# Input norm of a hybrid decoder layer: weight row by matmuls, bias row by a load, and a wider lag in the v projection

### Which function is being tuned?

```python
def _layernorm(x, g, b):
    xf = x.astype(jnp.float32)
    mu = jnp.mean(xf, axis=-1, keepdims=True)
    var = jnp.mean(jnp.square(xf - mu), axis=-1, keepdims=True)
    return ((xf - mu) * lax.rsqrt(var + LN_EPS) * g.astype(jnp.float32) + b.astype(jnp.float32)).astype(x.dtype)
...
xp = _layernorm(jnp.concatenate([meta, x_prompt], axis=1), ln0_g, ln0_b)
xs = _layernorm(x_sample, ln0_g, ln0_b)
...
proj = x @ w_in                       # D_MODEL 2048 to 7168 columns
q, zf, v, g, gate_b, gate_c, xin = jnp.split(proj, cuts, axis=-1)
```

### What does the change do?

The bias row is no longer spread by matmuls: a transfer writes it to all 128 partitions, in the queue of the input tiles, behind the second one. The weight row goes first in ScalarE's queue; it is spread with a row of ones that GpSimd sets instead of one from the constants, and is copied out of PSUM in four pieces, each after its matmul. The products of the first two tiles are ordered weight 0, weight 1, bias 0, bias 1; the small vectors and their transpositions move behind them. ScalarE copies tile 0 before it takes up the norm of tile 2. All four units of v weights are issued at once. The second half of v follows the first by three tiles instead of two.

```diff
+V_LAG = 3
 def v_items():
     items = []
-    for t in range(NLN + 2):
+    for t in range(NLN + V_LAG):
         if t < NLN:
             items.append((t, 0))
-        if t >= 2:
-            items.append((t - 2, 1))
+        if t >= V_LAG:
+            items.append((t - V_LAG, 1))
     return items
...
-    return [n for n, (tile, half) in enumerate(V_ITEMS) if tile + 2 * half == t - 1]
+    return [n for n, (tile, half) in enumerate(V_ITEMS) if tile + V_LAG * half == t - 1]
...
# TensorE
-            e.wait_ge(ld_cst, 16)
-            e.wait_ge(ld_row, 32)
+            e.wait_ge(rows_one, 1)
+            e.wait_ge(ld_row, 16)
             for x in range(4):
-                ins = e.matmul(ps[:, 4 + x, :], lhsT=ones[0:1, :], rhs=lnrow[:, 512 * x:512 * (x + 1)], start=True, stop=True)
-            ins.then_inc(bc_t.sem)
-            e.wait_ge(bc_a, 1)
-            for x in range(4, 8):
-                ins = e.matmul(ps[:, x, :], lhsT=ones[0:1, :], rhs=lnrow[:, 512 * x:512 * (x + 1)], start=True, stop=True)
-            ins.then_inc(bc_t.sem)
-            (transpositions of vecs and scin)
-            for t in range(NLN + 3):
+                e.matmul(ps[:, (4 + x) % 8, :], lhsT=one_row, rhs=lnrow[:, 512 * x:512 * (x + 1)], start=True, stop=True).then_inc(bc_t.sem)
+            for t in range(NLN + V_LAG + 1):
                 if t < NLN:
                     ln0_T(t)
                 if t == 0:
+                    (transpositions of vecs and scin)
+                elif t == 1:
                     e.wait_ge(sct_a, 1)
                     e.wait_ge(vec_c, 1)
# ScalarE
+            e.dma_start(out=lnrow[:, 0:2048], in_=ln0_g.rearrange("(o c) -> o c", o=1)).then_inc(ld_row, 16)
             e.dma_start(out=cst[:], in_=consts_d).then_inc(ld_cst, 16)
-            e.dma_start(out=lnrow[:, 0:2048], in_=ln0_g.rearrange("(o c) -> o c", o=1)).then_inc(ld_row, 16)
-            e.dma_start(out=lnrow[:, 2048:4096], in_=ln0_b.rearrange("(o c) -> o c", o=1)).then_inc(ld_row, 16)
...
-            e.wait_ge(bc_t.sem, bc_t.at["A"])
-            act(lnA, ps[:, 4:8, :].rearrange("p b c -> p (b c)"), AF.Copy).then_inc(bc_a)
+            for x in range(4):
+                e.wait_ge(bc_t.sem, bc_t.at[x])
+                act(lnA[:, 512 * x:512 * (x + 1)], ps[:, 4 + x, :], AF.Copy).then_inc(bc_a)
             ln0_norm(0)
-            e.wait_ge(bc_t.sem, bc_t.at["B"])
-            act(lnB, ps[:, 4:8, :].rearrange("p b c -> p (b c)"), AF.Copy).then_inc(bc_b)
             ln0_norm(1)
-            for t in range(NLN + 4):
+            for t in range(NLN + V_LAG + 2):
+                if t == 0:
+                    ln0_evac(0)
+                    (wait for scin's transposition and copy it)
                 if t + 2 < NLN:
                     ln0_norm(t + 2)
-                if t < NLN:
+                if 0 < t < NLN:
                     ln0_evac(t)
# VectorE
             ln0_stats(0)
+            e.wait_ge(ld_cst, 16)
+            e.tensor_copy(out=identb[:], in_=ident)
             ln0_stats(1)
+            ln0_weight(0)
+            ln0_weight(1)
+            ln0_bias(0)
+            ln0_bias(1)
             (small vectors, as before, without identb)
-            ln0_out(0)
-            ln0_out(1)
             for t in range(2, NLN):
                 ln0_stats(t)
-                ln0_out(t)
+                ln0_weight(t)
+                ln0_bias(t)
# GpSimd
-            load_units(0, 2)
+            e.memset(one_row, 1.0).then_inc(rows_one)
+            load_units(0, 4)
...
-            e.wait_ge(ln_g.sem, ln_g.at[1])
-            load_units(2, 4)
# SyncE
                 e.dma_start(out=xst[t % 3][:LN_ROWS[t]], in_=xsrc[t]).then_inc(ld_x[t % 3], 16)
+                if t == 1:
+                    e.dma_start(out=lnB, in_=ln0_b.partition_broadcast(128)).then_inc(bc_b, 16)
```

More of the change, by code:

```diff
@@ L387, in build_nc @@
         lnrow = arC[0:1, 12800:16896]
+        one_row = C2s[0:1].rearrange("p h s -> p (h s)")
         cout = arC[:32, 16384:17408]
@@ L463, in build_nc @@
         f_t1 = sem("f_t1"); f_c1 = sem("f_c1"); f_t2 = sem("f_t2"); f_c2 = sem("f_c2"); st_c = sem("st_c")
-        ld_A = sem("ld_A"); ld_B = sem("ld_B"); ld_row = sem("ld_row"); bc_t = sig("bc_t", "AB"); bc_a = sem("bc_a"); bc_b = sem("bc_b"); ln_sc = sem("ln_sc")
+        ld_A = sem("ld_A"); ld_B = sem("ld_B"); ld_row = sem("ld_row"); rows_one = sem("rows_one"); bc_t = sig("bc_t", range(4)); bc_a = sem("bc_a"); bc_b = sem("bc_b"); ln_sc = sem("ln_sc")
         ld_r = [sem("ld_r%d" % i) for i in range(9)]
@@ L512, in ln0_T @@
                 if t == 0:
-                    e.wait_ge(bc_b, 1)
+                    e.wait_ge(bc_a, 4)
                 if t >= 2:
@@ L681, in tensor_program @@
                 if t == 0:
+                    e.wait_ge(ld_vec, 64)
+                    e.transpose(out=ps[:, 1, 0:56], in_=vecs[0:56, :], identity=ident[:56, :56]).then_inc(vec_t)
+                    e.wait_ge(ld_sc, 16)
+                    for j in range(8):
+                        ins = e.transpose(out=ps[:, 0, j * 32:(j + 1) * 32], in_=scin[:, j * 128:(j + 1) * 128], identity=ident[:32, :32])
+                    ins.then_inc(sct_t)
+                elif t == 1:
                     e.wait_ge(sct_a, 1)
@@ L1013, in scalar_program @@
             e.dma_start(out=scin, in_=scin_d).then_inc(ld_sc, 16)
-            e.wait_ge(bc_t.sem, bc_t.at["A"])
-            act(lnA, ps[:, 4:8, :].rearrange("p b c -> p (b c)"), AF.Copy).then_inc(bc_a)
+            for x in range(4):
+                e.wait_ge(bc_t.sem, bc_t.at[x])
+                act(lnA[:, 512 * x:512 * (x + 1)], ps[:, 4 + x, :], AF.Copy).then_inc(bc_a)
             ln0_norm(0)
-            e.wait_ge(bc_t.sem, bc_t.at["B"])
-            act(lnB, ps[:, 4:8, :].rearrange("p b c -> p (b c)"), AF.Copy).then_inc(bc_b)
             ln0_norm(1)
-            e.wait_ge(sct_t, 1)
-            act(scT.rearrange("p j s -> p (j s)"), ps[:, 0, 0:256], AF.Copy).then_inc(sct_a)
-            for t in range(NLN + 4):
+            for t in range(NLN + V_LAG + 2):
+                if t == 0:
+                    ln0_evac(0)
+                    e.wait_ge(sct_t, 1)
+                    act(scT.rearrange("p j s -> p (j s)"), ps[:, 0, 0:256], AF.Copy).then_inc(sct_a)
                 if t + 2 < NLN:
                     ln0_norm(t + 2)
-                if t < NLN:
+                if 0 < t < NLN:
                     ln0_evac(t)
@@ L1162, in ln0_stats, with ln0_weight, ln0_bias @@
                 scalar(sm_[q][:R, 3:4], mv_[q][:R, 0:1], -1.0, ALU.mult).then_inc(ln_mv.sem)
-            def ln0_out(t):
+            def ln0_weight(t):
                 q, R = t % 4, LN_ROWS[t]
                 if t == 0:
-                    e.wait_ge(bc_a, 1)
+                    e.wait_ge(bc_a, 4)
                 fused(xst[t % 3][:R], xst[t % 3][:R], mv_[q][:R, 0:1], lnA[:R], ALU.subtract, ALU.mult).then_inc(ln_g.sem)
+            def ln0_bias(t):
+                q, R = t % 4, LN_ROWS[t]
                 if t == 0:
-                    e.wait_ge(bc_b, 1)
+                    e.wait_ge(bc_b, 16)
                 if t >= 2:
@@ L1350, in vector_program @@
             e.tensor_copy(out=lp[:].rearrange("p r h -> p (r h)"), in_=ps[:, 1, 40:56]).then_inc(vec_c)
-            e.wait_ge(ld_cst, 16)
-            e.tensor_copy(out=identb[:], in_=ident)
             e.wait_ge(vec_c, 1)
```

### What does the profiler show before the change?

The page is one execution under the profiler, slowest core; times in us unless marked ns, Lnnn a source line. Parts: engine busy times, 40 slices in busy tenths (PEclk is TensorE's granted clock), DMA queues, the critical chain, the costliest instruction groups (busy, mean ns, idle before and its releaser), DMA issues.

```text
span 1874.3 us, 27928 instructions; the slowest of 8 cores (1870.9 to 1874.3 us)
## 1 busy us (share of the span) xinstructions
PE 1764.9 (94%) x10913; PEld 1006.0 (54%) x10913; DVE 903.0 (48%) x1296; ACT 393.8 (21%) x708; POOL 231.0 (12%) x170
## 2 busy tenths in 40 slices
PE   4899999999999988969999999999999999999984
PEld 2454666666666643446545454655555555656532
DVE  5994355444444476781244535352423334251168
ACT  1444564333333200143000000000000000000023
POOL 1000211111111000016300000000000000000024
PEclk9999999999999999979999999999999999999988
DMA  8740998888888796283657777774654746556323
GB/s 161 178 135 14 99 84 73 73 77 73 74 69 75 126 237 125 24 91 46 104 78 143 119 143 112 162 91 57 79 72 64 90 55 81 72 65 82 55 67 146
DMA packets 286121, 176.56 MB, mean 94 GB/s; under 512 B 142875, under 2 KB 275155, under 8 KB 280981
## 3 DMA queue, kind: packets, MB, share of 16 engines
q0 software_dynamic: 245504, 115.35, 54.4%
q1 hardware_dynamic: 40193, 59.01, 10.6%
q10 hardware_dynamic: 296, 0.41, 0.1%
HBM read 272.14 MB, written 17.97 MB: 155 GB/s over the span
## 4 chain that ended last, share of the span: by engine, by line
PE 85%; DVE 7%; issue 5%; DMA 2%; ACT 1%; DVEq 0%; ACTq 0%; POOLq 0%; SPq 0%
PE ps L716 18%; PE ps L798 18%; PE ps L801 17%; PE ps L838 15%; PE ps L532 6%; PE ps L695 3%; DVE arC L1147 3%; PE ps L757 3%; DVE arC L1139 1%; PE ps L646 1%; DVE stn L1415 1%; PE ps L517 1%; DMA misc<-ln_b 1%; DMA slots<-w_down 1%; PE ps L770 0%
## 5 line engine op out<-in xcount | busy, mean ns | idle before, releaser
L716 PE MATMUL ps<-arB,slots 128*128 128x363 bf16 (+1 forms) x2304 | 373.1, 318 | 0.0
L1139 DVE TENSOR_TENSOR arA<-misc,ps 128x363 bf16<-128x363 f32 x132 | 70.4, 533 | 543.0 <-ACT misc L851 543.0
L716 PEld LDWEIGHTS ps<-arB,slots 128*128 128x128 bf16 x2304 | 221.6, 98 | 128.2 <-issue 9.1
L1139 DVE TENSOR_TENSOR arC<-arC,ps 128x512 f32<-128x512 f32 x320 | 218.0, 686 | 91.9 <-PE ps L838 66.7
L851 ACT ACTIVATE misc<-ps 128x363 f32<-128x363 f32 (+4 forms) x151 | 73.0, 483 | 866.2 <-PE ps L801 858.9
L838 PE MATMUL ps<-slots,arA 128*128 128x512 bf16 (+1 forms) x1008 | 232.7, 381 | 1.9 <-DVE arC L1139 0.8
L798 PE MATMUL ps<-arB,slots 128*128 128x363 bf16 (+1 forms) x1296 | 219.3, 324 | 9.4 <-ACT arB L851 9.4
L801 PE MATMUL ps<-arB,slots 128*128 128x363 bf16 (+1 forms) x1200 | 197.9, 318 | 0.0
L798 PEld LDWEIGHTS ps<-arB,slots 128*128 128x128 bf16 x1296 | 127.2, 99 | 87.9 <-issue 16.3
L838 PE MATMUL ps<-arA 128*128 128x512 bf16 (+1 forms) x576 | 143.2, 380 | 17.1 <-DMA slots<-w_down 10.7
L838 PEld LDWEIGHTS ps<-slots,arA 128*128 128x128 bf16 (+1 forms) x1008 | 92.2, 99 | 118.9 <-issue 17.4
(11 more groups left out here) (174 smaller groups left out, 1620.2 us busy)
## 6 DMA issues: line engine op xcount, KB each, us to landing
slots<-w_in POOLq DMA_DIRECT2D x55, 512.0 KB, 10.1
arC<-xo SPq DMA_DIRECT2D x16, 1024.0 KB, 8.7
slots<-w_down POOLq DMA_DIRECT2D x14, 1024.0 KB, 12.1
slots<-w_gate POOLq DMA_DIRECT2D x13, 1024.0 KB, 17.8
slots<-w_up POOLq DMA_DIRECT2D x12, 1024.0 KB, 13.1
arA<-w_up POOLq DMA_DIRECT2D x9, 1024.0 KB, 13.2
arC<-xp SPq DMA_DIRECT2D x8, 1024.0 KB, 8.1
arA<-w_gate POOLq DMA_DIRECT2D x8, 1024.0 KB, 18.9
```

The costliest lines, as they stand in the source:

```text
L716: ins = e.matmul(ps[:, own_bank(kind, j, gi), 0:c1 - c0], lhsT=wv[:, k, :], rhs=xnT[:, k, c0:c1], start=(k == 0), stop=(k == KC - 1))
L1139: return e.tensor_tensor(out=out, in0=in0, in1=in1, op=op)
```

### What were the times without the change?

| | before |
|---|---|
| median time | 1876.66 us (3 runs, lowest 1876.65) |
| the profiled execution | 1876.23 us |
| its span on the slowest core | 1874.3 us (all cores 1870.9 to 1874.3) |
| mean granted TensorE clock | 0.981 to 0.982 of full speed |
| TensorE matmul busy | 1764.9 us, 94% of the span |
| VectorE busy | 903.0 us, 48% |
| ScalarE busy | 393.8 us, 21% |
| GpSimd busy | 231.0 us, 12% |
| matmul busy in 0 to 60 us | 29.58 us (0.80, 6.60, 8.18, 2.43, 6.72 and 4.85 us in six stretches of 10 us) |
| matmul busy in 70 to 190 us | all of it |
| DMA share in 10 to 20, 20 to 30, 30 to 40 us | 1.09, 0.59, 0.58 |

### Faster or slower?

Run time stayed within half a per cent, down by 0.4%.

The changed kernel takes 1868.65 us (median of 20 runs, lowest 1866.02) against 1877.05 us before (20 runs). The ratio of the two times is 0.996, with a 95% interval of 0.9945 to 0.9976: the kernel is 8.4 us, 0.4%, faster. The profiled execution has a span of 1865.1 us on its slowest core, 9.2 us less than before, and 1858.8 to 1865.1 us over the cores. In some executions of every kernel here a few cores run at a lower clock and take longer; medians are taken over all executions, while the rows shown come from executions or cores that this did not touch.

The account below looks back on a forecast made before the run. The prediction had TensorE first waiting for the input norm, then limiting from 59.65 us. Statistics 11.5 us sooner minus 3.4 us of lag idle made 8.1 us less: 1868.6 us, range 1863.5 to 1874.5 us.

Parts of the forecast that it names:

- The sum: Whole kernel: third tile's statistics 11.5 us sooner, minus 3.4 us of new TensorE idle, gives 8.1 us less.
- The change takes the second spreading and copy off this path: Opening, before VectorE's products: the bias row's 7.16 us of matmuls and its copy no longer delay the third tile's statistics.
- the first product's 28.11 us: VectorE's opening before the change: first product starts only at 28.11 us because both rows are spread and copied first.
- the 26 us: Start of the third tile's statistics on VectorE, put at 26 us, 11.5 us sooner than 37.53 us.
- the bias load's landing (about 18 us): 1 MB bias load behind tile one: lands at about 18 us, then two bias products of 2.35 us and small copies.
- The weight row, put at 12 to 17 us: Opening: the weight row, now first in its queue, should be spread by 12 to 17 us.
- After v ... weights are there in time: After the v products TensorE is 94% busy and weights arrive in time, so the shift should last to the end.
- The lag's 3.4 us: v products: pairs begin one tile later, 7.7 us holding only 3.45 + 0.89 us of TensorE work; 3.4 us new idle.
- The strongest way to a slower kernel: Bias load, third tile and four weight loads share transfer engines; third tile's statistics back at 37.5 us would give 1880 us.

### Why was the prediction right in its time, and wrong in steps?

The main cause of the gain: in the first two tiles VectorE no longer stands still for TensorE's opening work. Before, it idled 14.5 us, from 12.8 to 27.3 us, until the small vectors were transposed, behind both spreadings; now its products start at 15.85 us, right behind the statistics, and the third tile's statistics come 11.7 us sooner. The longer lag takes 3.4 us of that back.

The order of the work is the smaller part. With the order alone changed, and both rows still spread one after the other through the same banks, VectorE's first product came 8.4 us sooner, but its bias products then waited 4.8 us for the second row's copy, and the third tile's statistics came 3.0 of the 11.7 us sooner. That kernel took 1872.1 us, 5.0 us less than before; 1.7 of these are TensorE's clock, whose low stretch fell one product sooner, and nobody had aimed at that. The other 8.7 us of the shift come with what opens TensorE and ScalarE sooner: the weight row used at 3.75 instead of 9.2 us, and the bias no longer behind the weight's copy in the same banks. No run separates these two.

- **The sum: right in its terms and its total, in part by luck (third point).** Foreseen were 11.5 us sooner for the third tile's statistics, 3.4 us back for the lag, 8.1 us less and 1868.6 us. Measured: 11.7 us, the first pair 4.0 us sooner (11.5 - 7.7 = 3.8 was foreseen), the next stage 8.6 us sooner, 1868.65 us. The shift lasted to the end, as said.
- **"The change takes the second spreading and copy off this path": half right.** They were on it: with the order alone changed, VectorE waited 4.8 us for the second copy. But no load is needed to take them off. With the bias spread by matmuls again, but right behind the weight's and in four other banks, the kernel took 1868.9 us, the same. The 7 us of matmuls cost nothing where TensorE is free; what cost was a bank to be emptied first, and VectorE's small copies ahead of its products, whose transposition stood behind both spreadings. The prediction put the first product's 28.11 us down to the spreadings and did not see that it waited for these copies.
- **What sets the 26 us: right number by luck, wrong cause.** The prediction let the bias load's landing (about 18 us) start the bias products. It landed at 15.7 us and nothing waited for it. Nor do the terms give 26: 18 us, two bias products of 2.35 us and 0.8 us of small copies make 23.5. The weight row, put at 12 to 17 us, was spread by 10.9 and copied by 11.6 us. VectorE's unbroken run starts with the constants at 12.6 us: the copy of the identity had moved ahead of tile 1's statistics, and the constants took 11.0 us to land instead of 3.3. That step was missing, and makes 2.1 us on the slowest core (tile 1 landed at 10.7). With the identity's copy put behind two products this wait was gone and the third tile's statistics started at 22.6 to 25.1 us over the cores, against 23.2 to 25.8, but whether the kernel gained by it stayed undecided (ratio to before 0.9919 to 1.0031).
- **"After v ... weights are there in time" held; within v they were not.** The sum had no term for the v weights. The second unit landed at 37.4 us and stopped the first product for 8.0 us, in slack. The fourth landed at 60.3 us, 2.1 us ahead of its use on the slowest core, and 0.8 to 2.1 us too late on four others. Three tiles of lag hid most of that.
- **The lag's 3.4 us: right as a price where weights are in time, wrong for this change.** With two tiles of lag and no bias load, 1864.7 us, 4.2 us less than with three; with two tiles of lag and the bias load, 1871.25 us, 2.6 us more. So the bias load makes the lag necessary: the pair of parts "load the bias, three tiles behind" costs 4 us against "spread the bias, two tiles behind".
- **The strongest way to a slower kernel named the right contention and the wrong victim.** It feared for the third tile's statistics. On the slowest core none after the first tile's waited for an input tile (on one other core the second tile's did, for 0.25 us); the weights gave way, and the third tile of lag hid it.

The late weights come from the bias load, not from the early issue: with the last two units issued at 20 instead of 4 us the second unit still landed at 37.3 us and the fourth at about 60; without the bias load the second landed at about 27 us and the fourth at about 53.

### What carries over to other kernels?

Work that only feeds a later step is free if it lies in an engine's idle time: look at what stands behind it in the same queue or bank before replacing it by a transfer. A broadcast load of 1 MB at the start is not free when weights and inputs already fill the transfer engines; it shows up as lateness of some other transfer, which a longer lag can hide at a price. A forecast that comes out right still needs the test of its steps: here the late constants stood in for the bias load that was expected to hold VectorE, and the lag, priced as pure loss, was what kept TensorE from waiting for weights.

### What did the runs show of the hardware?

- A small transfer can become the longest wait. The constants (232.5 KB) took 3.3 to 4.4 us over the cores when they were first in ScalarE's queue, and 8.4 to 11.0 us when they were second, issued 0.5 us later, behind the weight row and beside SyncE's and GpSimd's transfers. Neither other load alone explains it: without the bias load they took 9.0 to 11.8 us, with only two weight units at once 6.9 to 9.8, and with the loads of the changed kernel and two tiles of lag 7.3 to 11.3. The Trainium skill, "DMA: Bandwidth & Descriptors", section "Queues, rings and completion order", says that each transfer engine takes turns between the queues that have work for it, a packet at a time. The landings of a small transfer beside two busy queues agree with that; which of the two differences, place or time, is decisive was not tried.
- The transfer engines were full (DMA share 1.01 to 1.09) from 5 to 62 us of the changed kernel, and 1 MB more in SyncE's queue made GpSimd's second and fourth megabyte about 10 and 7 us later (37.4 against about 27 us, and 60.3 against about 53). Issuing the third and fourth 16 us earlier changed neither landing.
- The granted clock fell to 0.50, the lower of TensorE's two levels (1.2 of 2.4 GHz), in or just after idle stretches. With the order alone changed TensorE had stood since 43.7 us, and the clock was 0.88 from 46 to 47 us and 0.50 from 47 us on, before the product at 48.6 us began; it was back at 1.00 from 54 us on. In the changed kernel it was 0.50 from 33 to 36 us, while TensorE stood waiting for weights. In the kernel before, on its slowest core, it was still 1.00 when the first pair began at 59.65 us and 0.50 from 61 us on. Where this stretch lies decides its price: 1.7 us when it covers the first pair, after which TensorE is the limit, next to nothing when it covers the single product before it. Two cores of the kernel before that reached the first pair within 0.1 us of each other differ by this alone as far as the rows show, 1872.2 against 1874.0 us.
